# Norm boundaries worked in halves of the tokens, with the recurrent norm and the first output products moved into the attention loops

### What does this kernel compute?

```python
def rms_norm(x, g):
    y = x * lax.rsqrt(jnp.mean(x * x, axis=-1, keepdims=True) + NORM_EPS)
    return y * g

# layer 0: sliding-window attention beside a recurrent mixer; layer 1: NSA attention
for layer in range(2):
    h = rms_norm(x, mix_pre_g[layer])
    m = hybrid_swa_rwkv(h, ...) if layer % 2 == 0 else nsa_layer(h, ...)
    x = x + rms_norm(m, mix_post_g[layer])
    h = rms_norm(x, ffn_pre_g[layer])
    x = x + rms_norm(conv_ffn(h, ...), ffn_post_g[layer])
# third block: SwiGLU, dilated attention beside an LRU branch, SwiGLU
x = x + 0.5 * rms_norm(swiglu(rms_norm(x, pre1), ...), post1)
x = x + rms_norm(merged @ w_out, mix_post2)      # merged: gated sum of the two branches
x = x + 0.5 * rms_norm(swiglu(rms_norm(x, pre2), ...), post2)

# inside hybrid_swa_rwkv, after the recurrence (8 heads of 64): a norm per head and a gate
mean = jnp.mean(y, axis=-1, keepdims=True)
var = jnp.mean(jnp.square(y - mean), axis=-1, keepdims=True)
o_b = ((y - mean) * lax.rsqrt(var + eps) * ln_g + ln_b + bonus) * g
m = concatenate([o_a, o_b]) @ w_out              # o_a: sliding-window attention

# inside nsa_layer: three attentions over the same queries
m = (g0 * o_compressed + g1 * o_selected + g2 * o_window) @ w_out
```

### What was edited?

In a residual boundary the last output tile is computed in two halves of 256 tokens, into two PSUM banks, with the squares, the statistic, its root and the first two feature tiles of the next input product done by half; the matmuls on constants around the statistic go. At the last boundary all eight feature tiles are updated and stored by half. The phase `rwkv_out` becomes a guest: one of twelve steps is done in each turn of the sliding-window attention's loop. An `EarlyHead` starts the first four output tiles at the end of the attention loop. In the NSA part the compressed keys stand beside the window's keys, so that one matmul scores both, and the compressed attention of the two heads of a pair shares one transpose and one matmul.

```diff
+    def pe_half_block(self, pe, g, t, kk, bank, half):
...
+        mm = pe.matmul(bank[:, c], lo, x_hi[:, kk, c], start=False, stop=kk == kt - 1)
+        if half == 1 and g.at[t] + kk in g.ends:
+            mm.then_inc(self.mm, 1)
+        return mm
...
+    def pe_head(self, pe, g, norm):
...
+        def high(n):
+            kk, c = norm.pieces[n]
+            pe.wait_ge(self.x_hi_done, norm.hi0 + n + 1)
+            for t in range(HEADS_OUT):
...
+                    if t == HEADS_OUT // 2:
+                        norm.last_stat(pe)
+                pe.matmul(self.bank(g, t)[:, c], hi, x_hi[:, kk, c], start=n == 0, stop=False)
+                pe.matmul(self.bank(g, t)[:, c], lo, x_hi[:, kk, c], start=False, stop=False)
...
+        for n in range(last + 1):
+            if norm.halved and n == norm.halved:
+                low(n - 1)
+            high(n)
+            if n >= 1 and n != norm.halved:
+                low(n - 1)
+        pe.wait_ge(self.x_summed, (norm.event + 1) * (KD - 1))
+        pe.matmul(self.stat_bank[:], self.mean[:], self.acc[:], start=True, stop=True).then_inc(self.x_stat, 1)
+        low(last)
...
 class Boundary:
...
+        self.halved = 0 if first else HALVED if gain else KD
+        self.pieces = [(t, half) for half in TOKENS for t in range(self.halved)] + [(t, ALL) for t in range(self.halved, KD)]
...
+    def dve_halved(self, dve, m, second_half, roots):
+        late, n = self.halved, len(self.pieces)
+        roots(dve, 0)
+        for j in range(late):
+            self.update(dve, m, j)
+            self.add(dve, j)
+        for j in range(late - 1):
+            self.low(dve, j)
+        second_half(dve)
+        self.low(dve, late - 1)
...
+    def dve_last(self, dve, m, second_half, roots):
+        roots(dve, 0)
+        for n in range(2 * KD):
+            if n == 1:
+                second_half(dve)
+            if n == KD:
+                roots(dve, 1)
+            self.update(dve, m, n)
+            self.add(dve, n)
...
+def residual(k, g, m, gain_post, gain_pre, sem, wait_input=None, head=None):
...
+        act.wait_ge(summed, s0 + t - 2)
+        act.wait_ge(half_done, e + 1)
+        act.activation(k.sq[t % 2][:, TOKENS[0]], banks[0][:, TOKENS[0]], ACT.Square).then_inc(squared, 1)
+        half_root(0)
+        if gain_pre:
+            b.high(act, 0)
+        k.tile_ready(act, g, t)
+        act.activation(k.sq[t % 2][:, TOKENS[1]], banks[1][:, TOKENS[1]], ACT.Square).then_inc(squared, 1)
+        if gain_pre:
+            for n in range(1, HALVED):
+                b.high(act, n)
+        half_root(1)
+        if gain_pre:
             b.act(act)
...
+    def first_stat(pe):
+        pe.wait_ge(squared, n0 + KD)
+        pe.matmul(k.stat_bank[:, TOKENS[0]], k.mean[:], k.sq[t % 2][:, TOKENS[0]], start=False, stop=True).then_inc(stat, 1)
...
-        k.warm(pe, k.warm_bank, 3)
-        pe.wait_ge(squared, n0 + KD)
-        pe.matmul(k.stat_bank[:], k.mean[:], k.sq[t % 2][:], start=False, stop=True).then_inc(stat, 1)
-        k.warm(pe, k.warm_bank, 16)
+        for i in range(HEADS_OUT if head else 0, KD - 1):
+            k.pe_tile(pe, g, i, wait_input if i == 0 else None)
+        at = g.at[t]
+        firsts = [0] + [kk for kk in range(1, kt) if (at + kk) % UB == 0]
+        for first, end in zip(firsts, firsts[1:] + [kt]):
+            for half in range(2):
+                for kk in range(first, end):
+                    if kk == kt - 1 and half == 0:
+                        pe.wait_ge(summed, s0 + KD - 2)
+                        pe.matmul(k.stat_bank[:, TOKENS[0]], k.mean[:], k.acc[:, TOKENS[0]], start=True, stop=False)
+                    if kk == kt - 5 and half == 1:
+                        first_stat(pe)
+                    if kk == kt - 1 and half == 1:
+                        pe.wait_ge(root, r0 + 1)
+                        pe.matmul(k.stat_bank[:, TOKENS[1]], k.mean[:], k.acc[:, TOKENS[1]], start=True, stop=False)
+                    mm = k.pe_half_block(pe, g, t, kk, banks[half], half)
+                    if half == 0 and kk == kt - 1:
+                        mm.then_inc(half_done, 1)
...
+class RecurrentOut:
+    STEPS = (("mean", 0), ("mean", 1), ("var", 0), ("mean", 2), ("var", 1), ("mean", 3), ("var", 2), ("gate", 0), ("var", 3),
+             ("gate", 1), ("gate", 2), ("gate", 3))
...
+    def pe(self, pe, p):
...
+            last, u = self.STEPS[p - 1]
+            if last == "mean":
+                pe.wait_ge(self.centred, u + 1)
+            elif last == "var":
+                pe.wait_ge(self.root, 2 * u + 1)
+            else:
+                pe.wait_ge(self.gated, u + 1)
+        if what == "mean":
+            pe.matmul(self.bank, k.bones[:], mem.y[:, t], start=True, stop=True).then_inc(self.mean, 1)
+        elif what == "var":
+            pe.wait_ge(self.squared, t + 1)
+            pe.matmul(self.bank, k.bones[:], k.sq[t % 2][:], start=True, stop=True).then_inc(self.var, 1)
+        else:
+            pe.wait_ge(mem.loaded, 48)
+            pe.matmul(self.bank, mem.g2[:, t * P:(t + 1) * P], mem.sg[:], start=True, stop=True).then_inc(self.opened, 1)
...
+class EarlyHead:
...
+    def pe(self, pe, steps):
+        k, g = self.k, self.g
+        for n in range(self.n, min(self.n + steps, len(self.order))):
+            kk = self.order[n]
...
+            self.ready(pe, kk)
+            _, x_hi, x_lo = g.parts[0]
+            for t in range(HEADS_OUT):
+                bank, (hi, lo) = k.bank(g, t), k.weights(g, t, kk)
+                if n == 0:
+                    k.wait_bank(pe, g, t)
+                    pe.wait_ge(k.lo_done, g.unit(t, 0) + 1)
+                pe.matmul(bank[:], hi, x_hi[:, kk], start=n == 0, stop=False)
+                pe.matmul(bank[:], hi, x_lo[:, kk], start=False, stop=False)
+                mm = pe.matmul(bank[:], lo, x_hi[:, kk], start=False, stop=n == len(self.order) - 1)
+                if n == len(self.order) - 1:
+                    mm.then_inc(k.mm, 1)
...
+def paired_attention(k, mem, groups, parts, before, sem, head, guest=None):
...
                 turns(p)
             back_to_features(p - 2)
+            if guest:
+                guest.pe(pe, p)
             if 0 <= p - 1 < N:
                 mixes(p - 1)
+            if p >= N - 1:
+                head.pe(pe, 2)
...
+def nsa(k, z, mem, ready, sem, head):
...
+                    local_scores.append((half, q, mem.keys[r, pair, first:first + nw + NC], nw + NC, 0))
...
-                    local.append((half, q, mem.kc[r, pair * NC:(pair + 1) * NC], NC, 3 * P, 0,
...
+                    local.append((half, NC, at_comp, (0, half * 32), mem.table[:, 7 * P + t * NC:7 * P + (t + 1) * NC], slope, least))
...
-                    local_blocks.append((half, 0, mem.vc[:, at:at + V], 0))
...
+                local_blocks.append(((0, 0), mem.vc[:, pair * 2 * V:(pair + 1) * 2 * V], 2 * V, 0))
...
-        rout = rwkv_out(k, L0, core.done, prelude.bonus_done, sem)
...
-        swa_done = swa(k, z0, S, rout.done, sem)
+        rout = RecurrentOut(k, L0, core.done, prelude.bonus_done, sem)
...
+        head = EarlyHead(k, g, (4, 5, 6, 7, 0, 1, 2, 3), hybrid_ready)
+        swa(k, z0, S, core.done, sem, head, rout)
+        norm = residual(k, g, mix_m, "mix_post0", "ffn_pre0", sem, head=head)
...
+        head = EarlyHead(k, g, range(KD), lambda pe, kk: pe.wait_ge(heads_done, 4 + kk + 1))
+        nsa(k, z1, N, nsa_ready, sem, head)
...
```

More of the change, by code:

```diff
@@ L185, in pe_normed @@
-    def pe_normed(self, pe, g, event):
-        self.pe_head(pe, g, event)
+    def pe_half_block(self, pe, g, t, kk, bank, half):
+        kt, x_hi, x_lo = g.parts[t]
+        (hi, lo), c = self.weights(g, t, kk), TOKENS[half]
+        if half == 0:
+            if kk == 0:
+                self.wait_bank(pe, g, t)
+            if kk == 0 or (g.at[t] + kk) % UB == 0:
+                pe.wait_ge(self.lo_done, g.unit(t, kk) + 1)
+        pe.matmul(bank[:, c], hi, x_hi[:, kk, c], start=kk == 0, stop=False)
+        pe.matmul(bank[:, c], hi, x_lo[:, kk, c], start=False, stop=False)
+        mm = pe.matmul(bank[:, c], lo, x_hi[:, kk, c], start=False, stop=kk == kt - 1)
+        if half == 1 and g.at[t] + kk in g.ends:
+            mm.then_inc(self.mm, 1)
+        return mm
@@ new lines, in pe_head, with low @@
+    def pe_head(self, pe, g, norm):
+        kt, x_hi, x_lo = g.parts[0]
+        last = len(norm.pieces) - 1
+        def high(n):
+            kk, c = norm.pieces[n]
+            pe.wait_ge(self.x_hi_done, norm.hi0 + n + 1)
+            for t in range(HEADS_OUT):
+                hi, lo = self.weights(g, t, kk)
+                if n == 0:
+                    self.wait_bank(pe, g, t)
+                    pe.wait_ge(self.lo_done, g.unit(t, 0) + 1)
+                    if t == HEADS_OUT // 2:
+                        norm.last_stat(pe)
+                pe.matmul(self.bank(g, t)[:, c], hi, x_hi[:, kk, c], start=n == 0, stop=False)
```

(157 more changed lines are left out.)

343 lines of the change are left out of this document (179 added, 164 removed).

### What does the profiler show before the change?

One profiled execution on the slowest core, in us unless ns is written; L12 is line 12 of the kernel. 1 busy time (PEld: TensorE's weight loads), 2 busy tenths in 40 slices (PEclk: granted clock), 3 DMA queues, 4 the chain that ended last, 5 costly groups with the idle time before them and its releaser, 6 DMA issues.

```text
span 2917.6 us, 38374 instructions
## 1 busy us (share of the span) xinstructions
PE 2830.5 (97%) x16336; PEld 2282.3 (78%) x16336; DVE 1443.2 (49%) x2335; ACT 1059.8 (36%) x1585; POOL 16.4 (1%) x31
## 2 busy tenths in 40 slices
PE   7988799999999999999999999999999999999998
PEld 5786678888787887788887888876788788788886
DVE  5733566553434664755426443264633544554432
ACT  5533444332323663433224222234433522332221
POOL 0000000000000000000000000001000000000000
PEclk9998899999999999999999999999999999999999
DMA  4200022222341001222222222236222222132221
GB/s 145 81 15 3 22 80 94 94 94 94 114 141 51 2 1 58 94 94 94 94 94 87 93 94 92 94 114 105 91 86 78 69 94 94 62 115 94 94 94 65
DMA packets 67709, 238.84 MB, mean 82 GB/s; under 512 B 7848, under 2 KB 8360, under 8 KB 67028
## 3 DMA queue, kind: packets, MB, share of 16 engines
q1 hardware_dynamic: 60912, 219.36, 22.3%
q10 hardware_dynamic: 6628, 17.03, 2.5%
HBM read 228.23 MB, written 6.03 MB: 80 GB/s over the span
## 4 chain that ended last, share of the span: by engine, by line
PE 92%; DVE 4%; ACT 3%; issue 1%; DMA 0%; ACTq 0%; SPq 0%; DVEq 0%
PE psum L149 24%; PE psum L151 24%; PE psum L150 24%; PE psum L1068 3%; PE psum L1055 2%; PE psum L1047 2%; PE psum L172 2%; PE psum L173 2%; PE psum L181 2%; PE psum L667 2%; PE psum L1579 1%; PE psum L1721 1%; PE psum L1757 1%; PE psum L673 1%; DVE lru_xc L1522 1%
## 5 line engine op out<-in xcount | busy, mean ns | idle before, releaser
L149 PE MATMUL psum<-x_hi,w_hi 128*128 128x512 f32 x2184 | 883.7, 405 | 3.1 <-issue 1.6
L151 PE MATMUL psum<-x_hi,w_lo 128*128 128x512 f32 x2184 | 867.1, 397 | 0.0
L150 PE MATMUL psum<-x_lo,w_hi 128*128 128x512 f32 x2184 | 866.8, 397 | 0.0
L124 DVE TENSOR_TENSOR w_lo<-raw,w_hi 128x1024 fp32r<-128x1024 f32 x409 | 499.7, 1224 | 358.2 <-ACT w_hi L117 358.0
L117 ACT ACTIVATE w_hi<-raw 128x1024 fp32r<-128x1024 f32 x409 | 427.6, 1049 | 335.2 <-DMA raw<-w_down 83.6
L149 PEld LDWEIGHTS psum<-x_hi,w_hi 128*128 128x128 f32 x2184 | 412.5, 189 | 110.7 <-issue 10.5
L150 PEld LDWEIGHTS psum<-x_lo,w_hi 128*128 128x128 f32 x2184 | 412.7, 189 | 102.2 <-issue 5.3
L151 PEld LDWEIGHTS psum<-x_hi,w_lo 128*128 128x128 f32 x2184 | 412.4, 189 | 100.4
L149 PE MATMUL psum<-h_hi,w_hi 128*128 128x512 f32 x704 | 280.7, 399 | 0.0
L151 PE MATMUL psum<-h_hi,w_lo 128*128 128x512 f32 x704 | 279.1, 396 | 0.0
L150 PE MATMUL psum<-h_lo,w_hi 128*128 128x512 f32 x704 | 279.1, 396 | 0.0
(11 more groups left out here) (377 smaller groups left out, 2976.5 us busy)
## 6 DMA issues: line engine op xcount, KB each, us to landing
raw<-w_up SPq DMA_DIRECT2D x88, 512.0 KB, 3.2
raw<-w_down SPq DMA_DIRECT2D x44, 512.0 KB, 3.2
raw<-w_f1up SPq DMA_DIRECT2D x44, 512.0 KB, 3.2
raw<-w_f2up SPq DMA_DIRECT2D x44, 512.0 KB, 3.3
raw<-w_qkv SPq DMA_DIRECT2D x36, 512.0 KB, 3.3
raw<-w_blend SPq DMA_DIRECT2D x28, 512.0 KB, 3.2
raw<-w_f1down SPq DMA_DIRECT2D x22, 512.0 KB, 3.2
raw<-w_f2down SPq DMA_DIRECT2D x22, 512.0 KB, 3.2
```

The lines of the kernel that those rows point to most:

```text
L124: dve.tensor_tensor(self.w_lo[u % SLOTS][:], self.raw[u % SLOTS][:], self.w_hi[u % SLOTS][:].bitcast(F32), ALU.subtract).then_inc(self.lo_ ...
L149: pe.matmul(bank[:], hi, x_hi[:, kk], start=kk == 0, stop=False)
L150: pe.matmul(bank[:], hi, x_lo[:, kk], start=False, stop=False)
L151: mm = pe.matmul(bank[:], lo, x_hi[:, kk], start=False, stop=kk == kt - 1)
```

### How fast was the old version?

| | before |
|---|---|
| median of 3 runs | 2922.06 us (2917.5 to 2922.49) |
| the profiled execution's own time | 2919.41 us |
| its span | 2917.6 us |
| TensorE matmul busy | 2830.5 us, 97% |
| TensorE weight load busy | 2282.3 us, 78% |
| VectorE busy | 1443.2 us, 49% |
| ScalarE busy | 1059.8 us, 36% |
| chain that ended last | TensorE 92%, VectorE 4%, ScalarE 3%, issue 1% |

### What was expected?

TensorE was taken to bound the kernel nearly everywhere; savings of 23 us (norm as guest), 18 (boundaries), 12 (NSA) and 5 (attention tails) summed to 58 us, giving 2864 us, range 2842 to 2896, with chance 0.93 of faster.

### What happened to the run time?

Change in run time: -1.5%.

The kernel takes 2875.66 us (median of 4 runs, 2874.14 to 2876.55) against 2920.61 us before (the median of four runs, the three above among them), a ratio of 0.9848 (95% interval 0.9836 to 0.986), or 45 us less.

The account below looks back on a forecast made before the run.

Parts of the forecast that it names:

- Boundaries: Seven norm boundaries by halves: three feed-forward save 2.5 us each, three mixer 3.3 each, the last 1; 18 us saved.
- 1.2 had been allowed: Gap in TensorE's products left at a boundary after halving, 1.2 us in place of 5.5.
- the price of a feed-forward boundary: Shorter matmuls at 0.02 us more per pair: 1.3 us for a 22-block last tile, 0.5 for two halved input tiles.
- The last one: Last norm boundary, done by halves: 1 us saved.
- The feared case: Last tiles and heads: weight loads not hidden behind 256 columns, about 50 us more; with guest stalls near 2930 us; slower 0.04.
- NSA, forecast 12 us: NSA loop: 128 compressed-score records, a transpose and half of the compressed products go; 12 us saved.
- The attention tails: Ends of the two attention loops: early output products fill them, 5 us saved.
- The recurrent norm under the attention: Norm as guest in the sliding-window attention: about 79 us become 55, 23 us saved, allowing for a cold clock at the start.
- still fits beneath: Guest's attention loop: the norm's 14.9 us of VectorE work, added to the attention's 26.9, fits beneath TensorE.
- the failed term: Recurrent norm as guest of the sliding-window attention: 23 us saved.

### Why the prediction held, but for one term

The forecast was 2864 us, from 58 us saved; the kernel took 2875.7 us, 45 us less than before. The main causes of the gain are two: the norm boundaries in halves (with all boundaries whole again and the rest kept, the kernel took 2893.75 us, 18.1 more) and the merged NSA blocks (with these apart again, 2890.57 us, 14.9 more, of which 13.5 in the loop itself). The recurrent norm as a guest of the attention's loop gives 5.8 us (as a phase of its own again: 2881.48 us), and the early output tiles about 5 (4.7 us in the stretches where they stand). That makes some 44 of the 45.

- Boundaries, forecast 18 us: right in the sum, 19.6 us at the six boundaries with a next product and 18.1 by the kernel's time. The 5.5 us in which TensorE only kept warm became 0.3 us at a feed-forward boundary (1.4 behind NSA); 1.2 had been allowed. That the price of a feed-forward boundary came out as forecast, 1.75 us against 1.8, is luck, as it lay elsewhere. 256 columns have a pitch of 0.118 us and not 0.127, so that a pair of them costs only 0.003 us more than 512 columns. But a half-width last tile with its statistic takes 0.65 us more than a whole one of 22 blocks and 0.5 more than one of 8, and the four head tiles take 1.1 us more (24.7 in place of 23.6), some 0.4 of it for a statistic that now stands among them. Six boundaries gained 2.6 to 3.6 us each. The last one, forecast at 1 us, gained nothing: its tail of vector updates and stores fell by 0.3 us from the last matmul, and the half tiles took that back.
- The feared case, that weight loads cannot hide behind 256 columns: it did not come, as the pitch of 0.118 us shows. Its price was also mis-sized, at about 50 us: by the forecast's own counts, 336 pairs of matmuls in the seven last tiles and 144 in the six heads, each 0.233 us longer, it would have been some 112. The Trainium skill, "TensorE: Matmul & The Clock Gate", section "LDWEIGHTS (loading the stationary operand)", has a load take its columns divided by 1.2 in ns, for 128 columns an estimate of 107 ns. The traces agree to about 10%: their loads stand 112 ns apart in a row of them and 118 ns beneath the half-width matmuls.
- NSA, forecast 12 us for its matmuls: right, 13.5 us. TensorE bounded that loop (185.43 of 192.55 us busy before, 172.16 of 178.98 after), and with the blocks apart again it was back at 192.5 us. The attention tails, forecast at 5 us, gave 4.7.
- The recurrent norm under the attention, forecast at 23 us (79 us to become 55, which is 24): this is the term that failed, and it was mis-sized twice. The 79 us ended at 350 us, while the output product already began at 343.2, so the stretch was 72 us. And the step that the norm's vector work "still fits beneath" TensorE was wrong: the loop with the guest took 58.4 us, where the loop without one took 31.3 and the norm's matmuls were put at some 10. VectorE and ScalarE were each busy under 38 of the 58 us, so by busy time there was room; but the two hand over to each other in every turn, and the norm's steps lie in line with the attention's. The chain that ended last agrees: through the loop it spends 35.5 us on VectorE and ScalarE, and 1.5 us in the loop without a guest. With the mean and variance steps cut to 8 of 512 columns, TensorE's matmuls unchanged, this part fell to 13.9 us, the loop to 49.2 and the kernel to 2864.3 (one run).
- What part of that is order and what part is amount is half settled. With the guest's matmul behind the attention's in TensorE's queue, nothing else changed, the loop took 55.2 us and the kernel 2870.97. With the second halves of the norm's steps a turn later in the vector queues it took 64.0 us and the kernel 2881.15, though less of the chain lay on the vector engines (20.5 us); the cause of that stays open. The Trainium skill, "TensorE: Matmul & The Clock Gate", section "Architectural detail: the array is 16× 32×32, not 1× 128×128", has VectorE and ScalarE as strict first-in, first-out queues, and TensorE's as one that can pull weight loads ahead of matmuls; the traces agree in that the attention's products waited behind the guest's matmul, whose own wait was up to 2.3 us. The other 6 us between 55.2 and 49.2, in which the attention's normalisation waits among the norm's steps for a single output bank, was not taken apart. Two banks were not tried; the bank alone does not explain it, since the kernel with short steps has a single one too.

The end missed by 12 us, less than the failed term alone (23 less 5.8 is 17). That it missed by no more is in part luck: the merged NSA blocks gave 3 us more than forecast, the kernel before was 1.4 us faster by four runs than by the three that the forecast started from, the parts taken singly leave 1.5 us unexplained, and stretches whose code is unchanged moved by -3.6 and +1.9 us between the two traces.

### What carries over to other kernels?

A boundary where TensorE waits for a statistic can be hidden by halving the last tile, as long as the shorter matmul is still no shorter than its weight load: here 118 ns for 256 columns against loads 112 ns apart; shorter tiles were not run. Work that is moved into a loop as a guest has to be priced by the chain of waits through one turn and by its place in each in-order queue, not by the idle share of the engines that take it. Landmarks for a stretch should be the first and last instruction of its own work; a window with round ends can hold a part of the next stage.

### What did the runs show of the hardware?

The recurrence's last matmul ended at 268.7 to 274.3 us in nine profiled kernels (the one before, the changed one and seven variants), though the code up to it is the same; single phases move by that much, so a gain of 5 us must be read in its own stretch. In each of them the granted clock went to the lower of its two levels at 264.6 to 270.3 us, ahead of that end, among small 64x64 matmuls with waits of 1.1 to 1.9 us between them. In the attention's loop with the norm as its guest the same matmuls (260 or 261 records) kept TensorE busy 44.5 us at a granted clock of 0.93 (short vector steps), 47.7 at 0.90 (the guest's matmul behind the attention's), 49.7 at 0.85 (as changed) and 52.4 at 0.82 (second halves a turn later), with 4.7, 7.4, 8.7 and 11.6 us of idle: each microsecond of idle more came with 1.1 to 1.3 us of busy time more, at a lower clock.
